# Gate and up weights in blocks of half the rows with all features, and the scatter between up and down

## The edit

A block of gate or up now holds half of the 1024 rows with all 2048 features instead of all rows with half of the features. Partition p holds rows 8p to 8p + 7 of the weights, two adjacent ones in each transfer of 2 MB, which makes 16 KB in a row in HBM and in the buffer; before it was 4 KB. To match, the columns of h2 are permuted where VectorE writes it, and the router's weights are read in the same order. An expert's blocks are now gate, gate, up, up, down, down. Gate and up have two PSUM banks each, and the scatter has no banks of its own: that of expert n - 1 goes into gate's banks between up and down of expert n. The gather of a pair stands ahead of down of the expert before it, and the first and the last pair are taken out of the loop.

```diff
-def weight_block(io, expert, m):
-
-    half = slice(D * (m // 2), D * (m // 2) + D) if m < 4 else slice(D * (m - 4), D * (m - 4) + D)
-    if m < 4:
-        w = io["exp_w_gate" if m % 2 == 0 else "exp_w_up"]
-        return w[0, bass.ds(expert, 1), :, half].rearrange("a (c p) f -> p (a c) f", p=P)
-    return None
+def up_rows(io, expert, m, half):
+
+    w = io["exp_w_gate" if m < 2 else "exp_w_up"]
+    k = 4 * (m % 2) + 2 * half
+    return w[0, bass.ds(expert, 1), :, :].rearrange("a (p k) f -> p (a k) f", p=P)[:, k:k + 2, :]
...
-        src, dst = weight_block(io, expert, m)[:, ks, :], keep["ring"][slot][:, ks, :]
+        src, dst = up_rows(io, expert, m, half), keep["ring"][slot][:, ks, :].rearrange("p (k f) d -> p k (f d)", k=2)
...
-            sp.dma_start(w_router[:, :, :], io["router_w"][0].rearrange("(c p) e -> p c e", p=P)).then_inc(router_load, 16)
+            sp.dma_start(w_router[:, :, :], io["router_w"][0].rearrange("(p c) e -> p c e", p=P)).then_inc(router_load, 16)
...
-                dve.scalar_tensor_tensor(out=y[:, TILE_ORDER[t], :], in0=rest, scalar=stat[:, 3, t:t + 1], in1=rows[:, 2, :],
-                                         op0=ALU.mult, op1=ALU.mult).then_inc(h2_done, 1)
+                dve.scalar_tensor_tensor(out=y[:, TILE_ORDER[t], :].rearrange("s (k p) -> s p k", p=P),
+                                         in0=rest.rearrange("s (p k) -> s p k", p=P), scalar=stat[:, 3, t:t + 1],
+                                         in1=rows[:, 2, :].rearrange("s (p k) -> s p k", p=P), op0=ALU.mult, op1=ALU.mult).then_inc(h2_done, 1)
...
-        scatter = sb("scatter", P, SEQ)
+        scatter = sb("scatter", P, 2, SEQ)
...
-        silu = sb("silu", P, HALF)
+        silu = sb("silu", P, 2, HALF)
...
-        pG, pU = (ctx.enter_context(nc.psum_tensor(n, [P, HALF], F32)) for n in ("pG", "pU"))
-        pD, pX, pO = ([ctx.enter_context(nc.psum_tensor(f"{n}{i}", [P, HALF], F32)) for i in range(2)] for n in ("pD", "pX", "pO"))
+        pG, pU, pD, pX = ([ctx.enter_context(nc.psum_tensor(f"{n}{i}", [P, HALF], F32)) for i in range(2)] for n in ("pG", "pU", "pD", "pX"))
...
+            def spread(n, e):
+
+                pe.wait_ge(down_ev, 2 * n + 2 + GIVEN)
+                pe.wait_ge(scat_ev, n + 1 + GIVEN)
+                for u in range(2 * TILES):
+                    t, h = u // 2, u % 2
+                    if u >= 2:
+                        pe.wait_ge(scat_add, 2 * TILES * n + u - 1 + GIVEN)
+                    pe.matmul(pG[h][:, :], scatter[:, e, P * t:P * t + P], yexp[:, HALF * h:HALF * h + HALF], start=True,
+                              stop=True).then_inc(scat_mm, 1)
...
+                    if first and e == 0:
+                        pe.wait_ge(picked, 1)
+                        for g in range(2):
+                            gather(0, g)
+                    if e == 0:
+                        pe.wait_ge(gath_ev, 2 * i + 2 + GIVEN)
                     pe.wait_ge(silu_done, 2 * n + GIVEN)
-                    up_down(gate_mm, pG, 0)
+                    if not first:
+                        pe.wait_ge(scat_add, 2 * TILES * (n - 1) + GIVEN)
+                    up_block(gate_mm, pG, 0)
                     pe.wait_ge(gate_picked, n + 1 + GIVEN)
...
+                    up_block(gate_mm, pG, 1)
                     pe.wait_ge(hid_done, 2 * n + GIVEN)
-                    up_down(up_mm, pU, 1)
-                    pe.wait_ge(silu_done, 2 * n + 1 + GIVEN)
-                    up_down(gate_mm, pG, 2)
+                    for m in (2, 3):
+                        up_block(up_mm, pU, m)
+                    pe.wait_ge(silu_done, 2 * n + 2 + GIVEN)
+                    if not (first and e == 0):
+                        spread(n - 1, 1 - e)
                     pe.wait_ge(scat_ev, n + 1 + GIVEN)
-                    turn(0)
-                    up_down(up_mm, pU, 3)
-                    down(0)
-                    turn(1)
-                    down(1)
...
+                    if e == 1 and not last:
+                        pe.wait_ge(picked, i + 2)
+                        for g in range(2):
+                            gather(i + 1, g)
+                    for j in range(2):
+                        if e == 1 and not last:
+                            pe.wait_ge(gath_ev, 2 * i + 2 + j + 1 + GIVEN)
+                        turn(j)
+                    for j in range(2):
+                        down(j)
```

More of the change, by code:

```diff
@@ L1426, in body @@
                         if kind < 4:
-                            wait_alone(sp, (gate_mm, up_mm)[kind % 2], 4 * n + 2 * (kind // 2) + half + 1, sp_tick)
+                            wait_alone(sp, (gate_mm, up_mm)[kind // 2], 4 * n + 2 * (kind % 2) + half + 1, sp_tick)
                         else:
@@ L1445, in _, with gather, body @@
                 pe.sem_inc(given, GIVEN)
-            def body(i):
+            def gather(i, g):
+                for c in range(4):
+                    k = 4 * g + c
+                    for t in range(TILES):
+                        mm = pe.matmul(pX[g][:, P * c:P * c + P], h2[:, t, P * k:P * k + P],
+                                       pick[:, t].rearrange("p e s -> p (e s)"), start=t == 0, stop=t == TILES - 1)
+                mm.then_inc(gath_mm, 1)
+            def spread(n, e):
[7 more added lines that the diff above has]
+                              stop=True).then_inc(scat_mm, 1)
+            def body(i, first=False, last=False):
                 def half_block(e, m, half):
@@ L1452, in half_block, with up_block @@
                     return ring[slot]
[L1454 to L1467, removed]
                 for e in range(2):
                     n = 2 * i + e
-                    def up_down(which, psum, m):
+                    def up_block(which, psum, m):
                         for half in range(2):
[L1473 to L1481, removed]
+                            w = half_block(e, m, half)[:, :, :].rearrange("p k d -> p (k d)")
+                            for r in (2 * half, 2 * half + 1):
+                                k = 4 * (m % 2) + r
+                                for f in range(4):
+                                    s = f % 2
+                                    mm = pe.matmul(psum[f // 2][HEAD * s:HEAD * s + HEAD, :], xin[:, k, e, :],
+                                                   w[:, FF * r + HALF * f:FF * r + HALF * f + HALF], start=k == 0, stop=k == DC - 1)
                             mm.then_inc(which, 1)
@@ L1501, in down @@
                             mm.then_inc(down_mm, 1)
+                    if first and e == 0:
[4 more added lines that the diff above has]
+                        pe.wait_ge(gath_ev, 2 * i + 2 + GIVEN)
                     pe.wait_ge(silu_done, 2 * n + GIVEN)
-                    up_down(gate_mm, pG, 0)
+                    if not first:
+                        pe.wait_ge(scat_add, 2 * TILES * (n - 1) + GIVEN)
+                    up_block(gate_mm, pG, 0)
                     pe.wait_ge(gate_picked, n + 1 + GIVEN)
+                    pe.wait_ge(hid_ev, 2 * n + GIVEN)
                     for t in range(TILES):
@@ L1508, in body @@
                     mm.then_inc(scat_turn, 1)
+                    up_block(gate_mm, pG, 1)
                     pe.wait_ge(hid_done, 2 * n + GIVEN)
-                    up_down(up_mm, pU, 1)
-                    pe.wait_ge(silu_done, 2 * n + 1 + GIVEN)
-                    up_down(gate_mm, pG, 2)
-                    pe.wait_ge(scat_ev, n + 1 + GIVEN)
-                    turn(0)
-                    up_down(up_mm, pU, 3)
-                    down(0)
-                    turn(1)
-                    down(1)
[L1519 to L1529, removed]
+                    for m in (2, 3):
[3 more added lines that the diff above has]
+                        spread(n - 1, 1 - e)
+                    pe.wait_ge(scat_ev, n + 1 + GIVEN)
+                    if e == 1 and not last:
[8 more added lines that the diff above has]
+                        down(j)
+            body(0, first=True)
+            with pe.Fori(1, PAIRS - 1) as i:
                 body(i)
+            body(PAIRS - 1, last=True)
+            pe.wait_ge(scat_add, 2 * TILES * (EXPERTS - 1) + GIVEN)
+            spread(EXPERTS - 1, 1)
         @block.scalar
@@ L1535, in _, with gathered @@
                 act.sem_inc(given, GIVEN)
-            def body(i):
+            def gathered(i):
                 for g in range(2):
@@ L1540, in body @@
                     act.activation(xin[:, 4 * g:4 * g + 4].rearrange("p c e s -> p (c e s)"), pX[g][:, :], ACT.Copy).then_inc(gath_ev, 1)
+            def body(i, first=False, last=False):
                 for e in range(2):
                     n = 2 * i + e
-                    for j in range(2):
[L1544 to L1549, removed]
+                    act.wait_ge(scat_turn, n + 1 + GIVEN)
+                    if not first:
+                        act.wait_ge(scat_mm, 2 * TILES * (n - 1))
```

(40 more changed lines are left out.)

## The computation

```python
def expert_choice_moe(h, router_w, w_gate, w_up, w_down):
    bsz, seq, _ = h.shape
    cap = CAPACITY_FACTOR * seq // N_EXPERTS
    logits = jnp.einsum('bsd,de->bse', h, router_w).astype(jnp.float32)
    aff = jax.nn.softmax(logits, axis=-1)
    gates, idx = lax.top_k(jnp.swapaxes(aff, 1, 2), cap)
    bidx = jnp.arange(bsz)[:, None, None]
    xin = h[bidx, idx]
    hid = (jax.nn.silu(jnp.einsum('becd,edf->becf', xin, w_gate))
           * jnp.einsum('becd,edf->becf', xin, w_up))
    yexp = jnp.einsum('becf,efd->becd', hid, w_down) * gates[..., None].astype(h.dtype)
    return jnp.zeros_like(h).at[bidx, idx].add(yexp)
```

## Where the time went without the edit

| what | before |
|---|---|
| time, median of 3 runs | 1704.05 us (1703.67 to 1710.66) |
| the profiled execution: its time / its span | 1705.89 us / 1703.9 us |
| TensorE matmuls busy | 1487.5 us, 87% of the span |
| VectorE / ScalarE / GpSimd busy | 526.3 / 257.4 / 198.6 us |
| read from HBM / written | 470.76 MB / 28.31 MB |
| first choice of rows in the expert stage | at 728.87 us |
| DMA share and rate, 700 to 800 us | 0.79, 308 GB/s |
| DMA share and rate, 800 to 900 us | 1.02, 414 GB/s |
| TensorE matmuls busy, 800 to 900 us / 1500 to 1600 us | 94.33 us / 90.50 us |
| matmuls of gate and up, mean of one | 595 ns, two at a time |

### Its profile

One profiled execution on the slowest core, in us unless ns is written; L12 is line 12 of the kernel. 1 busy time (PEld: TensorE's weight loads), 2 busy tenths in 40 slices (PEclk: granted clock), 3 DMA queues, 4 the chain that ended last, 5 costly groups with the idle time before them and its releaser, 6 DMA issues.

```text
span 1703.9 us, 26170 instructions
## 1 busy us (share of the span) xinstructions
PE 1487.5 (87%) x11264; PEld 743.3 (44%) x11264; DVE 526.3 (31%) x725; ACT 257.4 (15%) x487; POOL 198.6 (12%) x358
## 2 busy tenths in 40 slices
PE   5999978787777779589999899899898998998996
PEld 2444444687777655343333333333333432433332
DVE  8756523466555365401101101110110111111012
ACT  2333311112111112110010010100100100100101
POOL 6122503233333311000000000000000000000000
PEclk7999988899899899789999999999999999999999
DMA  8144583644555654559999999999999999999995
GB/s 256 62 148 155 175 275 54 166 106 114 120 125 125 150 199 194 197 209 410 413 415 413 412 415 414 410 415 415 411 413 415 413 412 415 414 411 415 415 411 237
DMA packets 239963, 500.22 MB, mean 294 GB/s; under 512 B 131056, under 2 KB 140272, under 8 KB 223504
## 3 DMA queue, kind: packets, MB, share of 16 engines
q1 hardware_dynamic: 234112, 479.29, 75.5%
q0 software_dynamic: 5776, 19.82, 3.4%
HBM read 470.76 MB, written 28.31 MB: 293 GB/s over the span
## 4 chain that ended last, share of the span: by engine, by line
PE 33%; SPq 10%; DMA 10%; ACT 1%; issue 1%; DVE 1%; DVEq 0%; ACTq 0%
SPq L1134 10%; DMA ring<-in_exp_w_down 10%; PE pG L1480 9%; PE pU L1480 8%; PE pD L1499 6%; PE pO L1526 5%; PE pX L1462 4%; PE pX L1487 1%; ACT xin L1540 1%; ACT yexp L1555 0%; PE pX L1507 0%; DVE pick L1581 0%; DVE res L1612 0%; ACT hidT L1552 0%; ACT xin L1564 0%
## 5 line engine op out<-in xcount | busy, mean ns | idle before, releaser
L1480 PE MATMUL pU<-ring,xin 128*64 128x512 f32 x1024 | 226.8, 595 | 0.0
L1499 PE MATMUL pD<-ring,hidT 128*64 128x512 f32 x768 | 171.0, 595 | 18.6 <-ACT hidT L1552 11.3
L1600 DVE TENSOR_TENSOR res<-res,pO 128x512 f32<-128x512 f32 x128 | 88.0, 687 | 321.1 <-PE pO L1526 321.1
L1595 DVE TENSOR_TENSOR hid<-silu,pU 128x512 f32<-128x512 f32 x32 | 22.0, 687 | 518.2 <-PE pU L1480 518.2
L1526 PE MATMUL pO<-yexp,scatter 128*128 128x512 f32 x256 | 123.2, 618 | 20.2 <-ACT yexp L1555 20.2
L1480 PEld LDWEIGHTS pU<-ring,xin 128*64 128x64 f32 x1024 | 70.7, 137 | 132.5 <-issue 130.6
L1480 PE MATMUL pG<-ring,xin 128*64 128x512 f32 x512 | 114.8, 595 | 11.0 <-ACT xin L1540 11.0
L1480 PE MATMUL pG<-lent_slot,xin 128*64 128x512 f32 x512 | 113.0, 594 | 0.0
L1499 PEld LDWEIGHTS pD<-ring,hidT 128*64 128x64 f32 x768 | 54.2, 137 | 122.9 <-issue 96.2
L1526 PEld LDWEIGHTS pO<-yexp,scatter 128*128 128x128 f32 x256 | 39.4, 188 | 104.8 <-DVE res L1600 62.9
L1462 PE MATMUL pX<-pick,y 128*128 128x128 f32 x512 | 63.2, 283 | 14.2 <-DVE pick L1581 14.2
(11 more groups left out here) (222 smaller groups left out, 1741.8 us busy)
## 6 DMA issues: line engine op xcount, KB each, us to landing
ring<-in_exp_w_up SPq DMA_DIRECT2D x64, 2048.0 KB, 24.0
ring<-in_exp_w_down SPq DMA_DIRECT2D x48, 2048.0 KB, 21.4
ring<-in_exp_w_gate SPq DMA_DIRECT2D x32, 2048.0 KB, 23.6
lent_slot<-in_exp_w_gate SPq DMA_DIRECT2D x32, 2048.0 KB, 24.1
lent_slot<-in_exp_w_down SPq DMA_DIRECT2D x16, 2048.0 KB, 23.8
lent_slot<-in_rw_w_in SPq DMA_DIRECT2D x8, 1024.0 KB, 12.6
scratch_sw<-tok POOLq DMA_DIRECT2D x8, 512.0 KB, 3.8
scratch_bz<-bz POOLq DMA_DIRECT2D x16, 256.0 KB, 3.7
```

Source lines behind the costliest of these rows:

```text
L1480: mm = pe.matmul(psum[HEAD * s:HEAD * s + HEAD, :], xin[:, k, e, :], w[:, k, HALF * s:HALF * s + HALF], start=k == 0, stop=k == DC - 1)
L1499: mm = pe.matmul(pD[h][HEAD * s:HEAD * s + HEAD, :], hidT[:, j, c, HEAD * s:HEAD * s + HEAD], w[:, 4 * half + 2 * s + c % 2, HALF * h:HALF ...
L1595: dve.tensor_tensor(hid[:, j, :], silu[:, :], pU[:, :], ALU.mult).then_inc(hid_done, 1)
L1600: dve.tensor_tensor(cols, cols, pO[h][:, :], ALU.add).then_inc(scat_add, 1)
```

## Measured

Faster: a run takes 1.2% less time than it did.

| what | before | after |
|---|---|---|
| time, median | 1706.22 us (4 runs, 1703.67 to 1710.66) | 1686.68 us (4 runs, 1685.08 to 1688.13) |
| ratio after / before | | 0.988, 95% interval 0.9856 to 0.9904 |
| span of the profiled execution | 1703.9 us | 1683.7 us |
| DMA rate, 1000 to 1500 us | 413 GB/s | 426 GB/s |
| first choice of rows of the expert stage | 728.87 us | 730.28 us |

The kernel is 19.5 us faster by the medians, near the 22 us that were forecast. The profiled executions differ by 20.2 us, and the whole of it lies in the expert stage, which is 21.6 us shorter; the stages ahead of it took 1.4 us more in this execution. The forecast started from 1704 us, the median of three runs; a fourth one moved it to 1706.22 us. The interval of the ratio leaves a gain between 16 and 25 us, so the 2.5 us between forecast and measurement are not resolved by the medians.

A forecast was written before the change was run, and what follows sets the result against it. The prediction held the expert stage bound by its weight transfers, with TensorE close behind. From 1704 us it took 24 us for larger packets and added 2 us for start and h2 write: about 1682 us, 1671 to 1698 us 8 times in 10.

The forecast's parts named there:

- The size of the gain: Expert stage, 60 gate and up blocks: 614 us at 410 GB/s, 590 us at 427 GB/s, a gain of 24 us.
- two rates: Expert-stage transfers before: about 410 GB/s read as 4 KB packets, 421 GB/s as 8 KB down weights; 160 and 311 ns.
- a third one for 16 KB: Gate and up transfers in 16 KB packets: estimated 614 ns per packet per engine, or 427 GB/s.
- The strongest rival: Expert stage: down fast through contiguous reads; 16 KB pieces 64 KB apart at 400 GB/s, kernel about 1721 us; slower 0.07.
- TensorE's order: Expert stage: deferred scatter and early gather give 112 to 116 us a pair, under 118.5 us; no gain by itself.
- The start: Expert stage start: both gathers ahead of gate release the first buffer about 4 us later, some 1 us counting.
- The permuted write of h2: VectorE's write of h2 with permuted columns: may cost 1 us.
- the tail: After the last landing at 1681 us: rest of down, one scatter and the norm stay about 23 us.

## Looking back

### Why the prediction was right, and where its terms were off

**What set the time.** The main cause is the packet size of the gate and up weights: two adjacent rows with all features make 16 KB in one piece where there were 4 KB. With everything else of the change kept and these weights sent in 4 KB packets again, the kernel took 1711.17 us, against 1707.75 us for the kernel before and 1686.68 us for the change; with 8 KB packets it took 1695.34 us. Measured between landings for which TensorE waited, a transfer of 2.097 MB took 5.11 us in 4 KB packets, 4.98 us in 8 KB packets and 4.907 us in 16 KB packets, while the share of time in which the DMA engines had packets under way was near 1 in all three.

**The size of the gain.** The prediction read two rates off the kernel before, took them for 4 KB and 8 KB packets, and worked out a third one for 16 KB from them. That step held. Divided by the packets that each of the 16 engines handles (32, 16 and 8), a packet takes 160, 311 and 613 ns; 614 ns was the estimate. A packet thus costs some 8 to 9 ns beside its bytes. The 60 blocks of gate and up behind those loaded early are 120 transfers, 120 x (5.11 - 4.907) = 24 us, as forecast. The Trainium skill, in "DMA: Bandwidth & Descriptors", section "Why small descriptors are slow (HBM only)", states a fixed overhead of about three cycles per packet inside the DMA engine. The trace agrees in kind, for each doubling of the packet gave less than the one before, 11 GB/s and then 6 GB/s. In size the two differ: by the 850 MHz that the same page of the Trainium skill gives in its section "Specifications", three cycles are 3.5 ns, an estimate, and the 8 to 9 ns measured here decide.

**The strongest rival.** It was that the down weights had been fast for being read contiguously, and that pieces of 16 KB at a distance of 64 KB would be slow. With gate and up in 8 KB packets at that same distance, all weights ran at 419 to 423 GB/s without a seam between them, and in 16 KB packets at that distance gate and up ran at 427 GB/s, not at the 400 GB/s of the rival. For this layout the rival is out.

**TensorE's order.** The prediction said that the deferred scatter and the early gather gain nothing by themselves. That was right: with them, but with gate and up in 4 KB packets, the kernel took 1711.17 us against 1707.75 us before. The numbers given for TensorE were off. Its need of a pair in the old order was put at 119.7 us, above the 118.5 us that the faster transfers allow, so that the new order would have been needed to get the whole gain. It was not: with 16 KB packets and the old places of scatter and gather the kernel took 1687.25 us, against 1686.68 us with the new ones. The 119.7 us were read from the first pair, part of whose gather ran at a lower granted clock (5.62 us for its first 32 matmuls, 3.84 us for the other 32). At full clock a pair takes 117.9 us, measured in the kernel with the old places. This is just under the 118.4 us that its transfers take; that the two would be level was not foreseen. In the new order the first pair of the changed kernel, which lacks one scatter of 7.9 us, went from gate to gate in 103.1 us, so a pair needs about 111 us; 112 to 116 us was forecast. These 7 us a pair are slack that the transfers leave unused.

**The start.** It was forecast that the first buffer is released 4 us later, of which 1 us counts. The first transfer of the stage was issued 11.3 us after the choice of rows before and 14.4 us after it now, 3.1 us later. In the kernel before, the queue then ran short between the first two halves (224 GB/s from 740 to 750 us and 379 GB/s from 750 to 760 us). In the changed one it started later (151 GB/s from 740 to 750 us) but was full at once (426 GB/s from 750 to 760 us). The last landing of the changed kernel is estimated at 1657.8 us: four transfers of down in 8 KB packets at 4.98 us each, behind the last one of up, which landed at 1637.84 us. From the first issue to the last bytes it took 940.9 us before and then 913.1 us now, some 3 us more off than the 24 us of the packets. With 4 KB packets and all else as changed the same estimate gives 938.2 us, 2.7 us less than before at the same packet size. So the later start came back nearly whole.

**The permuted write of h2.** It was forecast at 1 us. The operation of VectorE that writes a tile of h2 (128x1024) went from 1.285 us to 2.00 us, 0.7 us slower. From the start of the last of these four to the choice of rows it took 27.49 us before and 27.98 us after, so 0.5 us of it show on the path. The whole stage from its first gating product to the choice of rows was nevertheless shorter, 103.95 us against 105.15 us, and that was the clock in the profiled execution of the kernel before: 16 matmuls of the output product took 8.83 us there, with a granted clock of 0.83 from 680 to 690 us, and 7.13 us at 1.00 after. Less 1.7 us for these and 0.5 us more for the write make the difference of 1.2 us. The lines of before and after:

```profile
682.25 8.83 PE L1258 MATMUL mo_ps<-lent_slot,turned_in 128*128 128x512 f32 x16 [0.80 <-ACT turned_in L1216]
```

```profile
684.86 7.13 PE L1256 MATMUL mo_ps<-lent_slot,turned_in 128*128 128x512 f32 x16 [0.80 <-ACT turned_in L1214]
```

The Trainium skill, in "SBUF — State Buffer", section "Door 1: The DMA port swizzle", says that consecutive accesses to one line of 16 bytes go at full rate and that each new line costs. The trace agrees with the direction: the writes, contiguous before, now step by 512 bytes and take the 0.7 us more.

**The term that was mis-sized: the tail.** The prediction said "the tail from the last landing [...] stays about 23 us". It took 22.9 us before (1681.0 to 1703.9), and about 26 us after (1657.8 to 1683.7). Lines of the kernel before, then of the changed one:

```profile
1681.03 3.65 PE L1499 MATMUL pD<-ring,hidT 128*64 128x512 f32 x16 [1.23 <-DMA ring<-in_exp_w_down]
```

```profile
1641.47 7.91 PE L1461 MATMUL pG<-yexp,scatter 128*128 128x512 f32 x16
...
1650.53 7.09 PE L1500 MATMUL pD<-lent_slot,hidT 128*64 128x512 f32 x32 [0.21 <-ACT hidT L1570]
1657.45 7.04 PE L1500 MATMUL pD<-ring,hidT 128*64 128x512 f32 x32
```

```profile
1652.00:1654.00 2.00, 2.00 (x12) 0.59 (x10) 0.00 (x0) 0.00 (x0) 0.00 (x0) 1.00 1.00 418
...
1658.00:1660.00 2.00, 2.00 (x12) 0.60 (x10) 0.00 (x0) 0.00 (x0) 0.00 (x0) 1.00 0.03 12
```

In windows of 2 us (the last number is GB/s) the DMA rate of the changed kernel fell from 418 GB/s before 1654 us to 12 GB/s from 1658 to 1660 us (the load of the norm's weights, 512 KB, is among these last bytes), while the second half of the last down block came up on TensorE only at about 1661 us (the block ran from 1657.45 us). Before, TensorE waited for that half and had 3.65 us of work left when it landed. Now a scatter stands between up and down and both down blocks run behind it in one piece, later than their weights. This cost about 3 us. The 4 KB version, which has the start and the tail of the change but not its packets, fits: its last landing, estimated in the same way, is 25.9 us ahead of its end, and its stage was 3.5 us longer than before (978.5 against 975.0 us). That the scatter's place causes it is read from the order in the timeline. It was not tried by moving the last scatter alone.

**The sum.** From the choice of rows to the end the profiled executions differ by 21.6 us: 3.1 us more up to the first issue, 27.8 us less from there to the last landing (24 us of them packets, the rest the start coming back), and 3.0 us more of tail. The forecast had 24 us less, 1 us more for the start, 1 us more for the write of h2 and nothing for the tail. The write of h2 lies ahead of this stretch. What the forecast lacks is the tail. The forecast gain of 22 us and the 19.5 us of the medians differ by less than the interval of the measurement, so the closeness of the total proves little; the terms do.

### What to carry to other kernels

When the DMA engines are full, look whether two packet sizes are at work in the same trace: their two rates give the cost of a packet, and here that predicted the gain of longer runs. An order of work that frees the second engine in line gains little while the first one stays the bound (here the two were level without it, and it gave at most a few us); what it can cost is at the two ends, the first release and the last piece of work behind the last transfer. Take the length of a turn of a loop from a turn in the middle, since the first one may run at a lower granted clock.

### What the runs showed of the hardware that was not expected

With 16 DMA engines full and everything in 8 KB packets, the rate was even to within 1% (419 to 423 GB/s in windows of 5 us), with 128 pieces at a distance of 64 KB as with contiguous reads. Going from 8 KB to 16 KB still took 1.5% off a transfer of gate and up (4.98 to 4.907 us), as forecast; for the 120 transfers this is about 9 us, and the medians, 1695.34 and 1686.68 us, differ by 8.7 us.

A write of VectorE (128x1024) whose elements step by 512 bytes took 2.00 us where the contiguous one took 1.285 us, with contiguous inputs in both.
